# A two-layer streaming encoder: the first layer's input normalised and projected in two halves of the tokens, with shift rows and sums of squares on TensorE

## The chip, the cores and the metric

One Trainium2 chip. The program runs on its 8 NeuronCores, which sit on two dies (cores 0 to 3 and 4 to 7). The metric is the device time of the slowest core, in microseconds (us).

## The reference, cut to what matters

Two layers over 1024 tokens of 1024 values, then a final norm. The change touches only the start of the first layer, up to the queries, keys, values and forget gates:

```python
mod = c_act @ ada_w[l] + ada_b[l]                     # c_act = silu(c)
sh1, sc1, g1, sh2, sc2, g2 = jnp.split(mod, 6, axis=-1)
h = _modulate(x, norm1_g[l], sh1, sc1)                # rmsnorm(x) * g * (1 + sc1) + sh1
...
proj = h @ w_in                                       # q, k, v and 16 gate columns z
logf = jax.nn.log_sigmoid((proj[..., 3 * D_ATT:] + b_f).astype(jnp.float32))
F = jnp.cumsum(logf, axis=1)
s = s + Fi[..., None] - F_k[:, :, None, :]            # s = q k^T / 8, masked, then softmax
```

## The kernel before

Each core owns 128 tokens and computes everything that these need in a window of 1024 tokens that ends with them. No core talks to another. Values lie with the 1024 features on partitions, as 8 blocks k of 128 (`KT = 8`), and tokens along the free dimension. To keep accuracy each operand of a matmul is split into a high part (rounded to fp32r) and a low part (the rest), and a product is three matmuls: high by high, high by low, low by high (`three`). `H[:, k, 0]` and `H[:, k, 1]` are the high and low part of the normalised input.

SyncE (SP) issues the loads in the order of its program. The weights of the input projection come as tiles of 512 KB into two raw buffers (`rawA`); ScalarE or GpSimd makes the high part and GpSimd the low part (`split`). The rows of the modulation matrix `ada_w` come in pairs (a scale row and a shift row for block k) into a ring of six (`ada_raw0`).

The start stage runs thus. ScalarE squares X, VectorE adds the squares (`ssA`), TensorE sums them over partitions with two matmuls against `mean_w` (L576), ScalarE makes `rstdA`. Then for each block k VectorE takes the dot products of two rows with `cb` = silu(c) broadcast (`row_dot`, L1201), makes the coefficient (L1224) and `tnA = X * rstdA` (L1234); ScalarE makes `hfA` and the rounded high part (L894, L895); GpSimd subtracts them for the low part (L543) and between these splits the weight tiles (L525); TensorE then adds block k to the first six operations (`FIRST_OPS`): the gate columns z for both halves of 512 tokens, the query pair 0 for its 258 tokens, the key pair 0 for both halves, and values for one of eight groups of 128 tokens. After block 7 it does the other seven value groups, and between them the scores of the first two units. All matmuls of projections and scores are recorded at L561. The gates go through ScalarE and VectorE to the bias rows, these out to DRAM and back broadcast (`bias<-scratch_f`).

Then come 48 units of attention (16 heads by three row blocks of 86). A unit n is: the transposes of unit n (L644), part a of its fillers, the scores of unit n + 2 (L561, L627), part b, in each third unit the values (`banks<-PT,V`), and part c. Fillers are steps (operation o, block k) of the projections still to come, dealt out over the units. On VectorE a unit is the low part of the turned weights (L1295), maxima (L1276), and one or two further rows of `ada_w` (L1201), all in one fixed order. When the last filler is done (`pj_ps` reaches OPS), SP starts the loads of the next stage's weights into `rawB`, since these lie over H; GpSimd splits them (L525), and the rest of the program hangs on it: output projection, ConvFFN, and the second layer.

## Time and profile before

| | us |
|---|---|
| time before, median of 3 runs | 884.24 (883.12 to 894.01) |
| span of the profiled execution, slowest core (core 3) | 899.1 |
| spans of its other cores | 875.7 to 897.6 |
| TensorE busy in that span | 791.3 (88%) |
| VectorE, GpSimd, ScalarE busy | 565.8, 426.0, 423.6 |

"PE busy" is time in which a matmul was running, not TensorE at its peak. "PEclk" is the clock granted to TensorE as a share of 2.4 GHz. DVE is VectorE, ACT ScalarE, POOL GpSimd, PEld the loading of weights into TensorE. The profiled execution took longer than the median; its cores differ mainly behind the attention stage, where the granted clock differs.

### The profile page before, as it was taken

What the parts mean: (1) busy time and instruction counts of PE and PEld (TensorE: products, weight loads), DVE (VectorE), ACT (ScalarE), POOL (GpSimd) and SP (SyncE); (2) the same over time, 40 slices, a digit from 0 to 9 for tenths busy, and PEclk for the clock granted to TensorE, in tenths of its full rate; (3) what the DMA queues carried; (4) which work ended last, traced back from release to release, by engine and by line L of the source; (5) the groups of instructions that cost most, each with busy time, mean ns of one, the idle gap of its engine ahead of it and who ended that gap; (6) DMA issues with size and microseconds to landing.
All of it is one profiled execution on the core that took longest, in us unless ns stands there. A gap on an engine that the chain in (4) does not pass through costs nothing.

```text
span 899.1 us, 14897 instructions; the slowest of 8 cores (875.7 to 899.1 us)
## 1 busy us (share of the span) xinstructions
PE 791.3 (88%) x5620; PEld 733.4 (82%) x5620; DVE 565.8 (63%) x1155; ACT 423.6 (47%) x795; POOL 426.0 (47%) x515
## 2 busy tenths in 40 slices
PE   0358988998999899987979999999998988999996
PEld 0135877897889779966979999999998988999996
DVE  3793667887787888768359978884543552443401
ACT  4624355555555556654457655554326523322201
POOL 0897544206422432219948999999982000000000
PEclk9988999999999999998989988888888877888899
DMA  8772244656655655538435787678887915787700
GB/s 264 246 223 71 97 121 163 213 184 204 186 177 185 217 198 151 162 83 269 142 117 181 252 252 232 235 244 278 278 266 224 325 52 184 240 268 246 230 1 24
DMA packets 49743, 172.69 MB, mean 192 GB/s; under 512 B 5906, under 2 KB 8338, under 8 KB 49544
## 3 DMA queue, kind: packets, MB, share of 16 engines
q1 hardware_dynamic: 41600, 145.84, 50.4%
q10 hardware_dynamic: 8072, 25.90, 9.8%
q8 instruction: 45, 0.74, 0.3%
q14 instruction: 26, 0.21, 0.1%
HBM read 171.13 MB, written 0.59 MB: 191 GB/s over the span
## 4 chain that ended last, share of the span: by engine, by line
PE 50%; POOL 21%; DVE 13%; issue 8%; ACT 4%; DMA 4%; SPq 0%; DVEq 0%; ACTq 0%; POOLq 0%
PE banks L561 47%; POOL splB L525 14%; POOL splA L525 3%; POOL H L543 2%; DVE banks L1276 2%; DMA z_raw<-in_w_z 2%; PE banks L644 2%; DVE K L1262 2%; DMA ada_raw<-in_ada_t 1%; DVE ada_raw L1201 1%; DVE PT L1295 1%; DVE Q L1257 1%; ACT Pr L948 1%; POOL splA L521 1%; ACT PB L1152 1%
## 5 line engine op out<-in xcount | busy, mean ns | idle before, releaser
L525 POOL TENSOR_TENSOR splB<-rawB,splB 128x256 fp32r<-128x256 f32 x272 | 245.9, 942 | 15.3 <-ACT splB L867 14.7
L1201 DVE CUSTOM_DVE_ANT_0 ada_raw<-ada_raw,cb,modb 128x1024 f32<-128x1024 f32 x112 | 162.8, 1461 | 12.4 <-DMA ada_raw<-in_ada_t 12.0
L561 PE MATMUL banks<-H,splB 128*128 128x258 f32 x1056 | 139.2, 298 | 7.8 <-DVE H L1405 4.5
L561 PEld LDWEIGHTS banks<-H,splB 128*128 128x128 f32 x1056 | 137.6, 210 | 9.5 <-DVE H L1405 4.9
L561 PE MATMUL banks<-H,splA 128*128 128x512 f32 (+1 forms) x576 | 129.3, 371 | 0.0
L521 POOL TENSOR_SCALAR splA<-rawA 128x256 fp32r<-128x256 f32 x80 | 40.8, 534 | 182.6 <-PE banks L561 182.2
L561 PEld LDWEIGHTS banks<-H,splA 128*128 128x128 f32 x576 | 96.9, 198 | 16.3 <-issue 1.0
L948 ACT ACTIVATE Pr<-banks,nm 86x1024 f32<-86x1024 f32 x48 | 53.4, 1113 | 96.5 <-DVE nm L1278 96.5
L561 PE MATMUL banks<-H2B,rawC 128*128 128x130 f32 x704 | 95.3, 309 | 2.5 <-DVE H2B L1401 1.9
L561 PEld LDWEIGHTS banks<-H2B,rawC 128*128 128x128 f32 x704 | 94.9, 224 | 2.9 <-DVE H2B L1401 2.1
L867 ACT ACTIVATE splB<-rawB 128x1024 fp32r<-128x1024 f32 x71 | 74.2, 1052 | 41.3 <-DVE mods L1201 31.3
L561 PE MATMUL banks<-splA,H 128*128 128x256 f32 x672 | 89.8, 284 | 2.0 <-DVE V L1267 2.0
L561 PEld LDWEIGHTS banks<-splA,H 128*128 128x128 f32 x672 | 84.1, 190 | 4.4 <-DVE V L1267 2.4
L525 POOL TENSOR_TENSOR splA<-rawA,splA 128x256 fp32r<-128x256 f32 x92 | 79.6, 896 | 1.8
L561 PE MATMUL banks<-hid,splB 128*128 128x256 f32 x528 | 71.1, 304 | 0.5 <-POOL splB L525 0.5
L561 PEld LDWEIGHTS banks<-hid,splB 128*128 128x128 f32 x528 | 70.6, 220 | 0.9 <-POOL splB L525 0.9
L1358 DVE SCALAR_TENSOR_TENSOR X<-banks,mods,X 128x258 f32<-128x258 f32 (+3 forms) x32 | 13.3, 418 | 90.7 <-PE banks L561 90.7
L1276 DVE CUSTOM_DVE_ANT_0 banks<-banks,bias 86x1024 f32<-86x1024 f32 x48 | 58.7, 1224 | 11.5 <-PE banks L627 7.6
L561 PE MATMUL banks<-K,Q 128*86 128x512 f32 x192 | 54.2, 405 | 3.6 <-ACT Pr L948 1.9
L1077 ACT ACTIVATE cG<-banks,conv_s 128x256 f32<-128x256 f32 (+1 forms) x44 | 22.4, 510 | 61.4 <-PE banks L561 61.4
L1295 DVE TENSOR_TENSOR PT<-banks,PT 128x688 fp32r<-128x688 f32 x48 | 41.9, 872 | 13.0 <-ACT PT L964 11.9
L1024 ACT ACTIVATE sq<-X 128x258 f32<-128x258 f32 (+3 forms) x32 | 11.7, 365 | 79.9 <-DVE X L1358 70.7
(140 smaller groups left out, 1214.1 us busy)
## 6 DMA issues: line engine op xcount, KB each, us to landing
rawC<-in_w_stream SPq DMA_DIRECT2D x82, 512.0 KB, 5.4
rawB<-in_w_stream SPq DMA_DIRECT2D x78, 512.0 KB, 5.1
ada_raw<-in_ada_t SPq DMA_DIRECT2D x65, 512.0 KB, 4.4
ada_raw<-in_ada_t ACTq DMA_DIRECT2D x31, 512.0 KB, 5.0
rawA<-in_w_stream SPq DMA_DIRECT2D x24, 512.0 KB, 5.0
ada_raw<-in_ada_t SPq DMA_DIRECT2D x8, 1024.0 KB, 10.3
bias<-scratch_f ACTq DMA_DIRECT2D x16, 512.0 KB, 4.8
X<-in_x_t SPq DMA_DIRECT2D x4, 1024.0 KB, 14.9
```

What stands on the lines that cost most here:

```text
L521: last = pool.tensor_scalar(to[:, 0, q], raw[:, q], 1.0, 1.0, ALU.mult, ALU.mult)
L525: last = pool.tensor_tensor(to[:, 1, q], raw[:, q], to[:, 0, q].bitcast(F32), ALU.subtract)
L543: last = pool.tensor_tensor(H[:, k, 1, q], hfA[:, k % 2, q], H[:, k, 0, q].bitcast(F32), ALU.subtract)
L561: last = pe.matmul(dst, stat, mov, start=start, stop=stop)
L644: last = pe.transpose(bank(b + kt // 4, kt % 4 * QR, kt % 4 * QR + QR), Pr[0:QR, n % 2, kt * P:kt * P + P], id_f[0:QR, 0:QR])
L867: A(split_slot(t)[:, 0], raw, ACT.Copy).then_inc(w_hiA, 1)
L948: A(Pr[0:QR, n % 2, :], PS[0:QR, 2 * (n % 2):2 * (n % 2) + 2, :].rearrange("p a b -> p (a b)"), ACT.Exp, bias=nm[0:QR, n % 2:n % 2 + 1], a ...
L1077: A(dst, bank(i % 4, CONV, CONV + m_out), ACT.Identity, scale=par[:, 2:3], bias=par[:, 3:4]).then_inc(cv0, 1)
L1201: V_.tensor_tensor_reduce(raw, raw, cb[:], 1.0, modb[:, b:b + 1], ALU.mult, ALU.add, mods[:, b:b + 1]).then_inc(ada_step, 1)
L1262: last = V_.tensor_tensor(K[64:128, slot, e, cols], PS[64 * e:64 * e + 64, b, :], K[0:64, slot, e, cols].bitcast(F32), ALU.subtract)
L1276: V_.tensor_tensor_reduce(s, s, bias[h % 2][0:QR], 1.0, NEG, ALU.add, ALU.max, mx[0:QR, i:i + 1]).then_inc(s_max, 1)
L1295: V_.tensor_tensor(low, PS[:, b:b + 2, 0:4 * QR].rearrange("p b (i q) -> p b i q", q=QR), high.bitcast(F32), ALU.subtract).then_inc(pt_lo, 1)
```

## The change

X is loaded as two halves of the tokens, XB (tokens 512 to 1023) and XA (0 to 511), and the first two weight tiles are issued ahead of it. XB goes through the whole start stage first, XA follows while TensorE is working on operations that need XB alone. Sums of squares are no longer added on VectorE: TensorE takes each 512-wide square block into an accumulating f32 matmul (`mean_square`). The shift rows leave VectorE: their part of `ada_w` is stored transposed in blocks, and TensorE makes each with 8 f32 matmuls of one column against `cc` (silu(c) as a column) (`shift_row`); ScalarE adds the bias. VectorE makes `tnA = X * coef * rstdA` and the low part itself; `hfA` and the low parts on GpSimd are gone. The operations before the first unit are 16 where they were 13: query and key pair 1 are among them. The rest are dealt over the same 40 units. The gates use Abs on ScalarE and are done per half. Buffers and banks are laid out anew (`splE` has two slots, six tiles may be split early). The diff, cut to its core:

```diff
-START_OPS = 2 + 3 + KT
-FIRST_OPS = 6
+FIRST_OPS = 5
+SQUARES_OP = 6
+THEN_OPS = 9
+TAIL_OPS = 11
+START_OPS = 16
...
+    ops = [("z", 0, 1, None), ("q", 0, 0, t), ("k", 0, 1, t + 1)] + [("v", 0, i, t + 2) for i in (4, 5, 6, 7)]
+    ops += [("k", 1, 1, t + 4), ("q", 1, 0, t + 5), ("z", 0, 0, None), ("k", 0, 0, t + 1)]
+    ops += [("v", 0, i, t + 2) for i in range(4)] + [("k", 1, 0, t + 4)]
...
+    for s in range(3 * UNITS):
+        while o < OPS and done * 3 * FILL_UNITS < total * (s + 1) and (k < KT - 1 or earliest(o) <= s):
+            units[s // 3][s % 3].append((o, k))
+            done += op_cost(o)
+            o, k = (o, k + 1) if k + 1 < KT else (o + 1, 0)
...
+            def load_first(k):
                 slot = 2 * k % ADA_RING
                 if 2 * k >= ADA_RING:
-                    sp.wait_ge(ada_step, 2 * k - ADA_RING + 2)
+                    sp.wait_ge(ada_step, k - ADA_RING // 2 + 1)
+                    sp.wait_ge(mv_ps, k - ADA_RING // 2 + 1)
                 sp.dma_start(ada_raw0[:, slot:slot + 2],
                              ada_t[2 * k:2 * k + 2].rearrange("b p k -> p b k")).then_inc(ada0_in[k], 16)
-                if k == 0:
-                    sp.dma_start(z_raw[:], w_z).then_inc(z_in, 16)
+            sp.dma_start(z_raw[:], w_z).then_inc(z_in, 16)
+            load(0)
+            load(1)
+            for j in range(4):
+                sp.dma_start(XB[:, 2 * j:2 * j + 2], x_t[1, :, 2 * j:2 * j + 2]).then_inc(xB_in[j], 16)
+            load(2)
+            load_first(0)
+            load_first(1)
+            load(3)
+            for k in range(2, KT):
+                load_first(k)
+            for j in range(2):
+                sp.dma_start(XA[:, 4 * j:4 * j + 4], x_t[0, :, 4 * j:4 * j + 4]).then_inc(xA_in[j], 16)
...
+            sp.wait_ge(f_done, 2)
...
-            split(0)
...
-                pool.wait_ge(hA_hi, k + 1)
-                for q in QUARTERS:
-                    last = pool.tensor_tensor(H[:, k, 1, q], hfA[:, k % 2, q], H[:, k, 0, q].bitcast(F32), ALU.subtract)
-                last.then_inc(hA_lo, 1)
-            for t in range(SPL_A + 1, T_Q_B):
+            for t in range(T_Q_B):
...
+            def mean_square(half, k):
+                pe.wait_ge(sqA_done, (1 - half) * KT + k + 1)
+                pe.matmul(bank(SUM_BANK_A), mean_w[:], sqA[:, k % 2], start=k == 0, stop=k == KT - 1).then_inc(sqA_used, 1)
+            def shift_row(k):
+                if k >= KT:
+                    return
+                pe.wait_ge(ada0_in[k], 16)
+                for j in range(KT):
+                    last = pe.matmul(bank(MV_BANK, k, k + 1), ada_raw0[:, (2 * k + 1) % ADA_RING, j * P:j * P + P], cc[:, j:j + 1],
+                                     start=j == 0, stop=j == KT - 1)
+                last.then_inc(mv_ps, 1)
...
+            pe.wait_ge(set_done, 1)
+            for k in range(KT):
+                mean_square(1, k)
+            pe.wait_ge(cact_done, 1)
+            shift_row(0)
...
                 pe.wait_ge(hA_lo, k + 1)
-                if k == 0:
-                    pe.wait_ge(rsA, 1)
                 for o in range(FIRST_OPS):
                     project(o, k)
-            for o in range(FIRST_OPS, START_OPS):
+                    if o == 1:
+                        shift_row(k + 1)
+            for o in range(FIRST_OPS, THEN_OPS):
+                for k in range(KT):
+                    project(o, k)
+                    if o == SQUARES_OP:
+                        mean_square(0, k)
+            for k in range(KT):
+                pe.wait_ge(hA_lo, KT + k + 1)
+                for o in range(THEN_OPS, TAIL_OPS):
+                    project(o, k)
+            for o in range(TAIL_OPS, START_OPS):
                 for k in range(KT):
                     project(o, k)
...
+            def square_half(half):
...
+                    x, signal = (XB, xB_in[k // 2]) if half else (XA, xA_in[k // 4])
+                    act.wait_ge(signal, 16)
+                    if (1 - half) * KT + k >= 2:
+                        act.wait_ge(sqA_used, (1 - half) * KT + k - 1)
+                    A(sqA[:, k % 2], x[:, k], ACT.Square).then_inc(sqA_done, 1)
...
+            def root_half(half):
+                n = 2 - half
+                act.wait_ge(sqA_used, n * KT)
+                r = rstdA[:, half * HALF:half * HALF + HALF]
+                A(r, bank(SUM_BANK_A), ACT.Ln, bias=eps_s[:]).then_inc(rtA, 1)
+                act.wait_ge(rtA, n)
+                A(r, r, ACT.Exp, scale=-0.5).then_inc(rsA, 1)
...
+            def input_high(half, k):
+                act.wait_ge(tnA_done, (1 - half) * KT + k + 1)
+                A(H[:, k, 0, half * HALF:half * HALF + HALF], tnA[:, k % 2], ACT.Identity,
...
+            w_high(0)
+            act.wait_ge(mod_in, 16 * 3)
+            A(cc[:], cc[:], ACT.Silu).then_inc(cact_done, 1)
+            w_high(1)
+            act.wait_ge(c_in, 16)
+            A(cb[:], cb[:], ACT.Silu).then_inc(cact_done, 1)
+            square_half(1)
+            nc.scalar.preload_act_table_set(ROOT_TABLE)
+            act.wait_ge(set_done, 1)
+            root_half(1)
+            w_high(2)
...
+                act.wait_ge(mv_ps, k + 1)
+                A(mods[:, M_SH1 + k:M_SH1 + k + 1], bank(MV_BANK, k, k + 1), ACT.Identity,
+                  bias=modb[:, M_SH1 + k:M_SH1 + k + 1]).then_inc(shA_done, 1)
+                act.wait_ge(shA_done, k + 1)
+                input_high(1, k)
                 if k == 1:
...
-                A(hfA[:, k % 2], tnA[:, k % 2], ACT.Identity, scale=a, bias=b)
-                A(H[:, k, 0], tnA[:, k % 2], ACT.Identity, scale=a, bias=b).then_inc(hA_hi, 1)
-                if k in (0, 2):
-                    w_high(2 + k // 2)
+                    w_high(3)
...
+            def gates(half):
+                A(l, z, ACT.Abs, bias=bf_s[0:NH, 0:1]).then_inc(z_abs, 1)
+                act.wait_ge(z_abs, n + 1)
+                A(l, l, ACT.Exp, scale=-1.0).then_inc(z_a, 1)
+                act.wait_ge(z_a, 2 * n + 1)
+                A(l, l, ACT.Ln, bias=one_s[0:NH]).then_inc(z_a, 1)
...
+            gates(1)
+            square_half(0)
+            root_half(0)
+            for o in range(1, SQUARES_OP + 1):
...
+            store_gates(1)
+            for k in range(KT):
+                input_high(0, k)
+            for o in range(SQUARES_OP + 1, THEN_OPS):
+                project_high(o)
+            gates(0)
+            for o in range(TAIL_OPS - 1, START_OPS):
+                project_high(o)
+                if o == TAIL_OPS + 1:
+                    store_gates(0)
+                if o == TAIL_OPS + 2:
+                    act.wait_ge(f_out, 16 * 2)
                     load_bias(0)
...
-            for k in range(1, KT):
-                dve.wait_ge(sqA_done, k + 1)
-                if k > 1:
-                    dve.wait_ge(ssA_done, k - 1)
-                V_.tensor_tensor(ssA[:], sqA[:, 0] if k == 1 else ssA[:], sqA[:, k % 2], ALU.add).then_inc(ssA_done, 1)
...
+            def scale_row(k):
                 dve.wait_ge(ada0_in[k], 16)
-                for i in range(2):
-                    row_dot(ada_raw0[:, (2 * k + i) % ADA_RING], 2 * k + i)
+                row_dot(ada_raw0[:, 2 * k % ADA_RING], 2 * k)
...
+            def scaled_input(half, k):
+                dve.wait_ge(coefA_done, k + 1)
+                dve.wait_ge(rsA, 2 - half)
+                if (1 - half) * KT + k >= 2:
+                    dve.wait_ge(hA_lo, (1 - half) * KT + k - 1)
+                V_.scalar_tensor_tensor(tnA[:, k % 2], (XB if half else XA)[:, k], coef[:, k:k + 1],
+                                        rstdA[:, half * HALF:half * HALF + HALF], ALU.mult, ALU.mult).then_inc(tnA_done, 1)
+            def input_low(half, k):
+                dve.wait_ge(hA_hi, (1 - half) * KT + k + 1)
+                h = H[:, k, :, half * HALF:half * HALF + HALF]
+                V_.scalar_tensor_tensor(h[:, 1], tnA[:, k % 2], mods[:, M_SH1 + k:M_SH1 + k + 1], h[:, 0].bitcast(F32),
+                                        ALU.add, ALU.subtract).then_inc(hA_lo, 1)
+            scale_row(0)
             for k in range(KT):
-                first_rows(k)
-                if k == 0:
-                    dve.wait_ge(rsA, 1)
-                if k >= 2:
...
-                V_.tensor_tensor(tnA[:, k % 2], X[:, k], rstdA[:], ALU.mult).then_inc(tnA_done, 1)
...
+                scaled_input(1, k)
+                if k + 1 < KT:
+                    scale_row(k + 1)
+                input_low(1, k)
...
+                V_.tensor_tensor_scan(lf_sum[0:NH, cols], zl[0:NH, cols], zb[0:NH, cols], 0.0, ALU.add,
+                                      ALU.subtract).then_inc(z_sum, 1)
...
+                    V_.tensor_tensor(lf_end[0:NH], total, lf_sum[0:NH, T - 1:T], ALU.add).then_inc(z_min, 1)
...
+            gates(1)
+            for o in range(1, SQUARES_OP + 1):
                 project_low(o)
...
+            for k in range(KT):
+                scaled_input(0, k)
+                if k:
+                    input_low(0, k - 1)
+            input_low(0, KT - 1)
+            for o in range(SQUARES_OP + 1, THEN_OPS):
+                project_low(o)
+            gates(0)
+            for o in range(TAIL_OPS - 1, START_OPS):
+                project_low(o)
```

The order of the instructions shows three places. First VectorE, one block k in the start stage. Before (the two ISA rows of 1024 are the scale and the shift row):

```order
L1201 ISA ada_raw_67,mods<-ada_raw_67,cb,modb 128x1024
L1201 ISA mods 128x1
L1201 ISA ada_raw_67,mods<-ada_raw_67,cb,modb 128x1024
L1201 ISA mods 128x1
L1224 SCALAR_TENSOR_TENSOR coef<-mods,gain 128x1
L1234 TENSOR_TENSOR tnA<-X,rstdA 128x1024
```

Now, for a block of XB:

```order
L1318 SCALAR_TENSOR_TENSOR tnA<-XB,coef,rstdA 128x512
L1288 ISA ada_raw_65,mods<-ada_raw_65,cb,modb 128x1024
L1288 ISA mods 128x1
L1310 SCALAR_TENSOR_TENSOR coef<-mods,gain 128x1
L1324 SCALAR_TENSOR_TENSOR H<-tnA,mods,H 128x512
```

One row of 1024 went, and the low part (L1324) came, behind the scale row of the next block. Second TensorE, from its first instruction on. Before:

```order
L576 MATMUL banks<-ssA,mean_w 128x512 x2
L561 MATMUL banks<-H,z_w 16x512 x6
L561 MATMUL banks<-H,splA 128x258 x3
L561 MATMUL banks<-H,splA 128x512 x6
L561 MATMUL banks<-splA,H 128x256 x3
```

Now, where the rows of `splE` are value groups:

```order
L612 MATMUL banks<-sqA,mean_w 128x512 x8
L620 MATMUL banks<-cc,ada_raw_65 128x1 x8
L597 MATMUL banks<-H,z_w 16x512 x3
L597 MATMUL banks<-H,splA 128x258 x3
L620 MATMUL banks<-cc,ada_raw_65 128x1 x8
L597 MATMUL banks<-H,splA 128x512 x3
L597 MATMUL banks<-splE,H 128x256 x6
```

The shift row of block k + 1 stands inside the step of block k, behind z and q. Third TensorE, the end of the start stage, as it is now (three value groups, scores 0, a value group, scores 1, then key pair 1 and the transposes of unit 0):

```order
L597 MATMUL banks<-splE,H 128x256 x72
L597 MATMUL banks<-K,Q 86x512 x4
L671 MATMUL banks<-causal_r,id_r 86x258
L597 MATMUL banks<-splE,H 128x256 x24
L597 MATMUL banks<-K,Q 86x512 x4
L671 MATMUL banks<-causal_r,id_r 86x258
L597 MATMUL banks<-H,splA 128x512 x24
L688 MATMUL banks<-id_f,Pr 128x86 x8
```

Before, one value group stood where the 24 matmuls of the key pair stand now.

## Rows read from the trace of the kernel before

**Rows 1.** Cores: span and mean granted TensorE clock.

```profile
core 3: 899.1 us, clock 0.905
core 5: 876.2 us, clock 0.962
```

**Rows 2.** Windows: stretch, PE, PEld, DVE, ACT, POOL busy us (instructions), PEclk, DMA, GB/s.

```profile
0.00:41.84 41.84, 3.75 (x4) 1.18 (x5) 22.79 (x29) 22.89 (x21) 16.71 (x19) 1.00 0.80 252
41.84:89.77 47.93, 34.05 (x144) 22.90 (x145) 29.10 (x35) 17.65 (x19) 42.09 (x39) 0.86 0.49 157
89.77:117.33 27.56, 22.91 (x180) 21.67 (x178) 18.46 (x37) 11.28 (x28) 15.96 (x23) 1.00 0.24 79
117.33:395.90 278.57, 266.05 (x1808) 232.93 (x1808) 221.12 (x440) 157.20 (x277) 90.82 (x137) 0.98 0.55 174
```

**Rows 3.** Waits of PE, 0 to 117 us: total, times, longest.

```profile
PE banks L561 <- POOL H L543: 27.2, 4, 13.3
PE banks L576 <- DVE ssA L1184: 24.8, 1, 24.8
```

**Rows 4.** Timeline: start, us, engine, line, what, xcount [idle before <- releaser].

```profile
24.58 1.28 DVE L1201 CUSTOM_DVE_ANT_0 ada_raw<-ada_raw,cb,modb 128x1024 f32<-128x1024 f32 x1
24.81 3.75 PE L576 MATMUL banks<-ssA,mean_w 128*128 128x512 f32 x4 [24.81 <-DVE ssA L1184]
28.66 1.11 ACT L886 ACTIVATE rstdA<-banks,eps_s 128x1024 f32<-128x1024 f32 x1
32.16 1.24 ACT L894 ACTIVATE hfA<-tnA,mods,coef 128x1024 f32<-128x1024 f32 x1 [1.29 <-DVE tnA L1234]
...
33.72 1.73 DVE L1201 CUSTOM_DVE_ANT_0 ada_raw<-ada_raw,cb,modb 128x1024 f32<-128x1024 f32 x1
...
35.98 1.21 DVE L1234 TENSOR_TENSOR tnA<-X,rstdA 128x1024 f32<-128x1024 f32 x1
...
101.66 1.59 DVE L1318 SCALAR_TENSOR_TENSOR bias<-lf_sum,pad_s 16x1024 f32<-16x1024 f32 x1
...
117.33 0.81 PE L644 MATMUL banks<-id_f,Pr 86*128 86x86 f32 x8 [2.66 <-ACT Pr L957]
```

**Rows 5.** Timeline of PE: z steps slow and fast, values, transposes, keys.

```profile
50.36 2.60 PE L561 MATMUL banks<-H,z_w 128*16 128x512 f32 x6 [2.45 <-POOL H L543]
...
86.29 1.55 PE L561 MATMUL banks<-H,z_w 128*16 128x512 f32 x6
87.67 1.91 PE L561 MATMUL banks<-H,splA 128*128 128x258 f32 x9
...
89.77 1.60 PE L561 MATMUL banks<-splA,H 128*128 128x256 f32 x12
91.21 1.60 PE L561 MATMUL banks<-splE,H 128*128 128x256 f32 x12
...
384.44 0.76 PE L644 MATMUL banks<-id_f,Pr 86*128 86x86 f32 x8
385.00 1.63 PE L561 MATMUL banks<-H,splA 128*128 128x512 f32 x6
```

**Rows 6.** Windows of the f32 matmuls from rawC, late in the program.

```profile
850.00:860.00 10.00, 10.00 (x92) 10.00 (x92) 1.00 0.16 59
```

**Rows 7.** DMA issues, 0 to 90 us: count, KB each, median us to landing.

```profile
cb<-in_c_row ACTq DMA_DIRECT2D x1, 512.0 KB, 8.3
gain<-in_gains ACTq DMA_DIRECT2D x1, 24.0 KB, 11.9
```

**Rows 8.** Groups of POOL and DVE: count, busy us, mean ns, idle before.

```profile
L525 POOL TENSOR_TENSOR splA<-rawA,splA 128x256 fp32r<-128x256 f32 x92 | 79.6, 896 | 1.8
...
L1262 DVE TENSOR_TENSOR K<-banks,K 64x512 fp32r<-64x512 f32 x32 | 22.1, 690 | 9.1 <-ACT K L932 8.6
...
L1531 DVE SCALAR_TENSOR_TENSOR Y<-X,gain,rstd 128x128 f32<-128x128 f32 x8 | 2.2, 348 | 1.5 <-ACT rstd L1038 1.5
```

**Rows 9.** Waits of PE, 117 to 396 us: total, times, longest.

```profile
PE banks L561 <- DVE PT L1295: 9.0, 6, 3.1
```

267 lines of the change are left out of this document (117 added, 150 removed).

## The prediction

> **What bounds the kernel now.** I read the spans of the cores first: they run from 876.2 us at a granted clock of 0.962 to 899.1 at 0.905 [rows 1]. The windows by stage then show where the change acts. There are three stretches ahead of 395.9 us [rows 2]: up to the first H step (41.84) TensorE is busy for 3.75 us; from there to 89.77 GpSimd is busy for 42.1 of 47.9 us and TensorE for 34.1; the rest of the start stage ends at 117.33 with the transposes of unit 0; and the units with fillers last 278.6 us, of which TensorE is busy for 266.1. The waits of TensorE say the same: 24.8 us for the sum of squares and 27.2 in four waits for low parts made on GpSimd [rows 3]. So the start is bound first by loading and summing X, then by the chain through GpSimd, and the units by TensorE's own work. Behind 395.9 the next weights are loaded and split only when the last filler is done, so whatever is won before that point moves the end by as much, and nothing is changed behind it. The sum is therefore: by how much does the last filler end before 395.9?
>
> **Prices.** In the upper state of the clock six z matmuls of 512 columns step on in 1.38 us (86.29 to 87.67), so 0.23 each; twelve of 256 in 1.44, 0.12 each, and I take 0.12 for 258 too [rows 5]. Behind a wait the six took 2.60 instead of 1.55 [rows 5]. An f32 matmul is recorded as two; the two of L576 took 3.75 us [rows 4], 1.9 each, in the lower state. In the upper one, 92 records of 128 columns fill 10 us [rows 6], 0.109 each, so a matmul of 512 columns costs 2 x 4 x 0.109 = 0.87. A shift row is 16 records of one column, which no row shows. What is left of each is the load of 128 weight columns: 0.07 by the eight f32 transposes (0.56 us, 384.44 to 385.00) [rows 5], at most the 0.109 of [rows 6]. That is 1.1 to 1.75 us a shift row; I take 1.4. On VectorE a 1024-wide product is 1.21 us, and a scale row 1.28 (1.73 beside GpSimd, the bound) [rows 4]. A 512-wide pass is 0.69 by the K rows, and a scalar_tensor_tensor 0.35 at 128 columns [rows 8], so 0.75 at 512; half of the 1.59 of [rows 4], 0.8, is the bound. ScalarE's 1024-wide activation with scale and bias is 1.24 [rows 4]; I take 0.8 for half of it.
>
> **The change, step by step.**
> First low part. cb is now fourth in its queue. It landed 8.3 us after its issue, gain, behind it, 11.9 [rows 7]; I put cb at 12 us, between 9 and 14. With the Silu the first square is ready at 13.7. Eight sums on TensorE are two at 1.9 and six at 0.87, 9.0 us: 22.7 (28.9 if all eight are slow). X itself is no longer what ends last: XB is half of the 4 MB that kept TensorE waiting until 24.8. The root at half width (half of 1.11, twice, with its fixed part: 1.3), the high part of tile 2 (1.1), bias and high part (1.1), and the low part behind VectorE's second scale row give 28.5 (27 to 34). Before it was 41.8. Gain here 13.
>
> XB's eight steps. The chain from one low part to the next is now z and q (0.69 + 0.36), shift row k + 1 (1.4), the matmul's end (0.2), its bias on ScalarE and a semaphore (0.4), the high part (0.8), the low part (0.75), hops 0.1: 4.7 us, from 4.1 (lower bounds) to 5.1. Queued behind the waiting low part on VectorE is the next product only. VectorE's own work is 0.75 + 1.28 + 0.4 + 0.75 = 3.2 (3.9 beside GpSimd) and TensorE's 1.05 + 1.4 + 0.69 + 0.72 = 3.9, so neither sets the pace; a row pair is 1 MB, 4.2 us even at the 252 GB/s of the first stretch [rows 2], and three are in flight, so loads don't either. I take 4.5 a step, 6.5 for the first, which is in the lower state: last low part at 28.5 + 6.5 + 6 x 4.5 = 62.0, step 8 done at 64.5.
>
> Cover for the second half. Two value groups (2.9 each) and eight sums of XA (8 x 0.87): 77.2. Key and query of pair 1: 5.6 + 2.85, to 85.6. Meanwhile ScalarE makes the root (1.3), then evacuates q, one key half and four values (14 short passes, for which I put 4.6), VectorE follows, and the first low part of XA comes at about 87. Eight steps of 1.45 (two 0.69 to 0.75 passes on VectorE; z and key on TensorE are 1.38): 98.7. Four value groups 11.5, two scores 2.1, the other key half of pair 1 5.6: 117.9. The gate chain (z done at 98, two ScalarE and three VectorE passes, to DRAM and back, maxima, exponential) ends at about 119: before, 14 us lay between the end of the bias row, 101.66 + 1.59, and 117.33 [rows 4], and I keep these 14 behind a bias row at 105. So unit 0 begins at 118.5 where it began at 117.33: the 13 us won at the head are spent on 14 us of added operations, 8 shift rows (11) and the longer sums, 13.9 against 3.75. **Start stage: +1** (bounds -6 to +6).
>
> Units. Query 1 and both halves of key 1 are out: 24 x 0.12 + 48 x 0.23 = 13.9 us of TensorE work, in a stretch where it is busy for 266 of 278.6 us. Against it: VectorE works 221 us there [rows 2]; in a stretch of 265 it would be 82% busy (without the moved low parts, some 4.5 us) where it was 79%, and its fixed order already made TensorE wait 9.0 us in six waits for turned weights [rows 9]. I add 2 us (0 to 6). **Units: -12** (-14 to -8).
>
> Moved at no cost: the weight splits 2 to 5 lie under XB's steps on an otherwise idle GpSimd (tile 4 is landed and split by about 66, and is wanted at 77); without that cover each would cost 4 x 0.90 = 3.6 us for the low part alone [rows 8]. SP's loads of the modulation rows for the units wait for the bias rows now; they are wanted after 121.
>
> Sum: -12 + 1 = **-11 us**. The profiled execution would be 899.1 - 11 = 888; as all of it lies ahead of the stage in which the cores differ in clock, the same 11 come off the median: 884.2 - 11 = **873 us**.
>
> **A rule weighed.** The row of transposes shows 128-column weight loads stepping on every 0.07 us [rows 5]. The Trainium skill, "TensorE: Matmul & The Clock Gate", section "LDWEIGHTS (loading the stationary operand)", gives such a load as its columns over 1.2 GHz, 0.107 us. By it a shift row would be 1.7 us instead of 1.4 and the start some 2 us longer: about 875. The trace, where it has the thing, is below the rule.
>
> **The rivals.**
> A, the start is shorter than the chain I add up: squares begin at 11, a step takes 4.1, and the sums run fast. Then unit 0 begins at 111, the units give 14: -20, 864. For it: the lower price of every row above is a measured one. Against: every one would have to hold.
>
> B, the units don't give back what TensorE is relieved of, because VectorE's order (one or two modulation rows a unit, 1.28 to 1.75 each, waiting for loads that stand behind weight tiles in SP's queue) sets their pace. Then the units lose only 4 to 8: 877 to 881. For it: the longest wait for turned weights is 3.1 us [rows 9]. Against: VectorE has a fifth of the stretch to spare [rows 2].
>
> C, ends on the other side: TensorE stays in the lower state in XB's steps, since each has a wait of 0.5 to 1 us in it. Then z, q and the shift row take 2.5 us more a step, and key and values 1.4 more: 4 us on 6 or 7 steps, +25, and the whole is 884 - 11 + 25 = 898, slower. It decides against the change from 11 us on, 1.6 us a step. For it: before, z took 2.60 behind waits of 2.45 us [rows 5]. Against: the work here is 3.9 of 4.7 us. [...]
>
> D, the change doesn't do what it says: the first low part isn't earlier, since cb, or the load of the rows behind XB, comes after 20 us. +5: 878.
>
> **How the numbers follow.** My own case, -5 to -17: 0.52. A: 0.18. B and D: 0.18. C: 0.12, a third of it beyond 2%. The predicted time is that of the likeliest, 873. The range takes in most of A and B: 861 to 886 leaves out C and the ends of A. Two per cent, about what a measurement of this kernel tells from no change, is 17.7 us, so faster means below 866.6: A, 0.18. Slower means above 901.9: 0.03. Within: 0.79.
>
> **What would show it.** The first H matmul near 28.5, steps of 4.5 with z at 0.23 a matmul; unit 0's transposes at 118.5; the last filler at 385, 266.5 us behind them; from there 503 us as before. Shift rows well over 1.75 us, z at 0.45, or a unit stretch over 272 us would show C or B. The prediction is wrong if the last filler ends before 378 or after 393.

## The result, and the profile after

The changed kernel is slower: 913.6 us, the median of 4 runs (911.2 to 914.5), against 884.8 us before; the ratio is 1.033 (95% interval 1.030 to 1.035). The prediction was 873 us, with a range of 861 to 886. The kernels' times from here on are medians of executions in the faster of two states, since now and then the cores of a die show a lower granted clock and the whole takes some per cent longer.

The cores and the windows by stage come first, the two views that answer to [rows 1] and [rows 2]. The windows are cut at the first product of H (33.70), at the start of the fifth of XB's eight steps (57.14), at the end of those steps, at XA's first step (109.06), at unit 0's transposes (145.65) and at the last filler (428.50).

```profile
core 0: 912.7 us, clock 0.949
core 5: 899.8 us, clock 0.957
```

```profile
0.00:33.70 33.70, 11.95 (x32) 5.55 (x32) 5.48 (x12) 15.06 (x20) 9.28 (x17) 0.95 0.89 254
33.70:57.14 23.44, 22.29 (x124) 18.97 (x124) 12.94 (x21) 4.89 (x9) 5.65 (x6) 0.78 0.43 156
57.14:85.60 28.46, 22.93 (x102) 19.47 (x103) 7.32 (x13) 5.07 (x10) 4.39 (x9) 0.64 0.60 187
109.06:145.65 36.59, 31.35 (x178) 23.70 (x179) 25.39 (x43) 16.46 (x32) 13.29 (x16) 1.00 0.22 73
145.65:428.50 282.85, 255.44 (x1736) 223.74 (x1736) 215.97 (x435) 152.35 (x268) 79.55 (x128) 0.96 0.52 170
428.50:912.70 484.20, 431.09 (x3487) 418.84 (x3486) 275.18 (x613) 214.71 (x453) 259.51 (x301) 0.96 0.65 215
```

The head works as meant: 33.7 us where it was 41.84. Everything behind it is long. The granted clock is 0.64 while XB's last steps run. In the units TensorE has 10.6 us less work than in [rows 2] (255.44 against 266.05), yet the stretch is 4.3 us longer, so its idle time went from 12.5 to 27.4 us. (The granted clock there is 0.96 where it was 0.98, so the work itself fell by somewhat more.) The waits of TensorE and VectorE in the units (total, times, longest), beside [rows 9]:

```profile
PE banks L688 <- DVE O L1406: 12.7, 7, 6.9
PE banks L597 <- DVE PT L1400: 8.8, 7, 2.4
PE banks L688 <- DVE PT L1400: 6.0, 2, 5.7
...
DVE ada_raw L1288 <- DMA ada_raw<-in_ada_t: 22.7, 13, 8.3
```

Two places show where the time went. The first is the turn from XB's fifth step to its sixth: ScalarE's timeline, its DMA issues (ACTq) among it, and then TensorE's.

```profile
55.58 0.72 ACT L950 ACTIVATE H<-tnA,mods 128x512 fp32r<-128x512 f32 x1
55.59 0.50 ACTq L974 DMA_DIRECT2D causal_f<-in_causal  x1
...
60.42 4.76 ACTq L977 DMA_DIRECT2D pad_s<-in_pad  x1
65.23 0.26 ACT L966 ACTIVATE mods<-banks,modb 128x1 f32<-128x1 f32 x1 [8.93 <-issue]
```

```profile
52.34 0.87 PE L597 MATMUL banks<-H,z_w 128*16 128x512 f32 x3 [0.38 <-DVE H L1324]
53.05 0.52 PE L597 MATMUL banks<-H,splA 128*128 128x258 f32 x3
53.41 1.84 PE L620 MATMUL banks<-cc,ada_raw 128*128 128x1 f32 x16
55.11 0.93 PE L597 MATMUL banks<-H,splA 128*128 128x512 f32 x3
55.88 0.87 PE L597 MATMUL banks<-splE,H 128*128 128x256 f32 x6
57.14 0.86 PE L597 MATMUL banks<-H,z_w 128*16 128x512 f32 x3 [0.39 <-DVE H L1324]
...
67.08 1.46 PE L597 MATMUL banks<-H,z_w 128*16 128x512 f32 x3 [5.53 <-DVE H L1324]
68.34 0.85 PE L597 MATMUL banks<-H,splA 128*128 128x258 f32 x3
68.99 3.41 PE L620 MATMUL banks<-cc,ada_raw 128*128 128x1 f32 x16
72.26 1.63 PE L597 MATMUL banks<-H,splA 128*128 128x512 f32 x3
...
74.96 1.48 PE L597 MATMUL banks<-H,z_w 128*16 128x512 f32 x3
...
82.86 1.48 PE L597 MATMUL banks<-H,z_w 128*16 128x512 f32 x3
```

ScalarE ends the fifth high part and issues seven loads of constants, from 55.59 to 65.2; the last takes 4.76 us. I read that as a full queue, since SyncE issued the 2 MB of XA at the same moment (from 55.74); the trace shows only how long the issue took. Only then comes the bias of the shift row that TensorE had ready at about 60. TensorE idles 5.53 us and goes on at the lower clock: its sixth and seventh steps take 7.9 us each (67.08 to 74.96 to 82.86), where a fast one takes 4.80 (52.34 to 57.14). The eighth has no shift row in it. In the kernel before, ScalarE issued the same seven at the same step:

```profile
57.24 1.24 ACT L894 ACTIVATE hfA<-tnA,mods,coef 128x1024 f32<-128x1024 f32 x1 [3.37 <-POOL H L543]
57.28 0.46 ACTq L900 DMA_DIRECT2D causal_f<-in_causal  x1
...
60.58 0.51 ACTq L903 DMA_DIRECT2D pad_s<-in_pad  x1
70.72 1.24 ACT L894 ACTIVATE hfA<-tnA,mods,coef 128x1024 f32<-128x1024 f32 x1 [11.10 <-POOL H L543]
```

There they took 3.8 us and not 9.6, none more than 0.74, and held nothing up: ScalarE had just waited 3.37 us for GpSimd and waited for it again until 70.72.

The second is in the units: SyncE's queue, then VectorE, then TensorE.

```profile
153.26 4.78 SPq L474 DMA_DIRECT2D ada_raw<-in_ada_t  x2
158.09 9.48 SPq L498 DMA_DIRECT2D rawA<-in_w_stream  x3
167.61 14.01 SPq L474 DMA_DIRECT2D ada_raw<-in_ada_t  x5
```

```profile
172.70 1.28 DVE L1288 CUSTOM_DVE_ANT_0 ada_raw<-ada_raw,cb,modb 128x1024 f32<-128x1024 f32 x1 [6.16 <-DMA ada_raw<-in_ada_t]
```

```profile
174.44 0.83 PE L688 MATMUL banks<-id_f,Pr 86*128 86x86 f32 x4 [6.88 <-DVE O L1406]
```

Three weight tiles stand in a row; the third must wait until the first has landed and been split. The modulation row behind them is issued at 167.61, VectorE waits for it 6.16 us with all its later work behind, and TensorE waits 6.88 us for VectorE.

### The profile page after: what moved, and what is told of

Same layout as the page of the kernel before. It is cut to its first block, busy times and chain, and to the rows that moved or that the text cites. A ratio compares the mean times of both kernels' runs of the same rounds, so it can differ in the third digit from the quotient of the medians.

```text
span 912.7 us, 15221 instructions; the slowest of 8 cores (899.8 to 912.7 us)
## 1 busy us (share of the span) xinstructions
PE 796.9 (87%) x5776; PEld 727.1 (80%) x5776; DVE 552.0 (60%) x1154; ACT 421.0 (46%) x818; POOL 377.1 (41%) x483
## 4 chain that ended last, share of the span: by engine, by line
PE 50%; POOL 14%; DVE 14%; issue 8%; ACT 7%; DMA 6%; ACTq 1%; SPq 0%; DVEq 0%; POOLq 0%
PE banks L597 44%; POOL splB L573 13%; DMA ada_raw<-in_ada_t 3%; DVE banks L1381 2%; DVE ada_raw L1288 2%; PE banks L688 2%; PE banks L612 2%; PE banks L620 2%; DMA cb<-in_c_row 2%; DVE Q L1362 1%; DVE K L1367 1%; ACT PB L1246 1%; DMA rawA<-in_w_stream 1%; DVE H L1324 1%; DVE PT L1400 1%
## 5 line engine op out<-in xcount | busy, mean ns | idle before, releaser
L1288 DVE CUSTOM_DVE_ANT_0 ada_raw<-ada_raw,cb,modb 128x1024 f32<-128x1024 f32 x104 | 147.2, 1418 | 48.1 <-DMA ada_raw<-in_ada_t 47.7
L597 PE MATMUL banks<-H,splB 128*128 128x258 f32 x1056 | 131.2, 285 | 13.8 <-POOL splB L573 8.5
L597 PEld LDWEIGHTS banks<-H,splB 128*128 128x128 f32 x1056 | 128.6, 192 | 16.5 <-POOL splB L573 10.4
L597 PE MATMUL banks<-H2B,rawC 128*128 128x130 f32 x704 | 80.9, 278 | 2.7 <-DVE H2B L1509 1.9
L597 PEld LDWEIGHTS banks<-H2B,rawC 128*128 128x128 f32 x704 | 80.6, 194 | 3.0 <-DVE H2B L1509 2.1
L597 PE MATMUL banks<-splA,H 128*128 128x256 f32 x576 | 78.5, 288 | 0.0
L597 PEld LDWEIGHTS banks<-splA,H 128*128 128x128 f32 x576 | 72.9, 193 | 1.6 <-DVE V L1372 0.2
L573 POOL TENSOR_TENSOR splA<-rawA,splA 128x256 fp32r<-128x256 f32 x88 | 69.9, 825 | 6.9 <-ACT splA L925 5.2
L1381 DVE CUSTOM_DVE_ANT_0 banks<-banks,bias 86x1024 f32<-86x1024 f32 x48 | 58.7, 1223 | 15.7 <-PE banks L671 11.0
L1466 DVE SCALAR_TENSOR_TENSOR X<-banks,mods,X 128x258 f32<-128x258 f32 (+3 forms) x32 | 13.4, 418 | 90.1 <-PE banks L597 90.0
L688 PE MATMUL banks<-id_f,Pr 86*128 86x86 f32 x384 | 42.0, 252 | 25.3 <-DVE O L1406 13.0
L688 PEld LDWEIGHTS banks<-id_f,Pr 86*128 86x128 f32 x384 | 36.8, 150 | 31.7 <-DVE O L1406 14.4
L1048 ACT ACTIVATE PT<-banks 128x688 fp32r<-128x688 f32 x48 | 35.7, 744 | 31.6 <-PE banks L688 31.0
```

Of the source, the lines that this page charges most:

```text
L573: last = pool.tensor_tensor(to[:, 1, q], raw[:, q], to[:, 0, q].bitcast(F32), ALU.subtract)
L597: last = pe.matmul(dst, stat, mov, start=start, stop=stop)
L688: last = pe.transpose(bank(b + kt // 4, kt % 4 * QR, kt % 4 * QR + QR), Pr[0:QR, n % 2, kt * P:kt * P + P], id_f[0:QR, 0:QR])
L1048: A(PT[:, 0, :, r * QR:r * QR + QR].rearrange("p (b i) q -> p b i q", b=2), PS[:, turn_bank(n):turn_bank(n) + 2, 0:4 * QR].rearrange("p b ...
L1288: V_.tensor_tensor_reduce(raw, raw, cb[:], 1.0, modb[:, b:b + 1], ALU.mult, ALU.add, mods[:, b:b + 1]).then_inc(ada_step, 1)
L1381: V_.tensor_tensor_reduce(s, s, bias[h % 2][0:QR], 1.0, NEG, ALU.add, ALU.max, mx[0:QR, i:i + 1]).then_inc(s_max, 1)
```

## The experiments

In the table each figure but the time is the median over the eight cores of one profiled run: the first product of H, from it to unit 0's transposes (start), from there to the end of the last filler (units), and from there to the end. The rest never moved (482 to 485 us), so the difference between two kernels lies almost wholly in the first three. The time is that of the slowest core, so a difference of times and the sum of its stages can be some us apart.

| kernel | time, us | first H | start | units | rest |
|---|---|---|---|---|---|
| before | 884.8 | 40.8 | 75.5 | 278.9 | 484.8 |
| after | 913.6 | 32.4 | 108.7 | 283.0 | 483.3 |
| e1 constants behind step 8 | 918.6 | 32.7 | 110.0 | 283.6 | 484.1 |
| e2 shift rows on VectorE | 901.6 | 34.7 | 96.3 | 282.1 | 483.6 |
| e3 one tile between rows | 900.7 | 32.6 | 108.6 | 270.7 | 482.0 |
| e4 row of c first | 913.3 | 33.2 | 106.8 | 283.7 | 483.7 |
| e5 constants at the start | 911.0 | 38.5 | 101.1 | 283.3 | 482.5 |
| e6 = e5 + e3 | 902.0 | 39.1 | 101.0 | 272.6 | 483.3 |
| e7 = e5 + e3 + e2 | 891.8 | 39.5 | 90.1 | 271.2 | 483.6 |
| e8 before, with e3's edit | 883.5 | 40.8 | 76.0 | 279.0 | 484.0 |
| e9 constants behind step 1 | 907.2 | 32.4 | 101.0 | 284.9 | 483.2 |
| e10 = e9 + e3 + e2 | 884.1 | 33.5 | 90.1 | 269.9 | 483.4 |
| e11 = e10, squares first | 890.7 | 37.8 | 91.8 | 270.5 | 482.1 |
| e12 = e11, kept busy | 891.7 | 37.5 | 92.2 | 270.9 | 482.6 |
| e13 = e10 + e14 | 882.7 | 30.3 | 92.6 | 271.2 | 484.0 |
| e14 input first | 909.8 | 27.2 | 108.5 | 283.2 | 483.7 |
| e15 = e13, rows two ahead | 887.1 | 35.9 | 89.4 | 269.1 | 482.5 |
| e16 = e2 + e3 + e14, constants on SyncE | 881.2 | 30.8 | 91.6 | 271.2 | 482.6 |
| e17 = e16 without e2 | 892.9 | 27.9 | 101.1 | 270.9 | 484.2 |

### The units: e3 and e8

e3 changes SyncE's program alone (`due` grows where tiles were loaded before):

```diff
             for n in range(UNITS):
-                for _ in range(sum(dots(n))):
+                for i in range(sum(dots(n))):
                     load_row(sp, j)
                     j += 1
+                    if i == 0 and ahead < due:
+                        load(ahead)
+                        ahead += 1
...
-                        for t in range(ahead, min(T_OUT_A, op_kind(o)[3] + (op_kind(o)[0] == "v") + 1 + AHEAD_A)):
-                            load(t)
-                            ahead = t + 1
+                        due = max(due, min(T_OUT_A, op_kind(o)[3] + (op_kind(o)[0] == "v") + 1 + AHEAD_A))
```

> In the units SyncE's queue issues at most one weight tile between two units' row loads, in place of up to three in a row (the third of which waits until the first has landed and been split: 9.5 us at 158 us, 9.8 at 251, with the row loads behind it). Theory 1, these are what VectorE's 22.7 us of waits for rows and TensorE's longest waits (6.9, 5.7) come from: TensorE's idle time in the units falls from 27.4 to about 15 us as in the kernel before, 913.6 - 12 = 902 us (899 to 906). Theory 2, the idle time comes from how the operations are spread over the units (even shares of 40 units, other order of pairs and values): 912 to 915 us, with the waits <-DVE O and <-DVE PT as long as now.

Measured: 900.7 us, 12.9 less; the units are 12.3 us shorter (283.0 to 270.7), the stages ahead of them as they were. VectorE's and TensorE's waits there in e3, to be held against the rows above:

```profile
DVE ada_raw L1294 <- DMA ada_raw<-in_ada_t: 7.8, 8, 1.6
...
PE banks L603 <- DVE PT L1406: 10.9, 8, 1.9
PE banks L694 <- DVE O L1412: 6.7, 6, 2.2
```

Theory 1 holds: the rows' waits fell from 22.7 to 7.8 us, and TensorE's longest from 6.9 to 2.2. e8 puts the same edit into the kernel before.

> The kernel before with the same edit of SyncE's queue alone (one weight tile between two units' row loads). Theory 1, the wait for rows behind tiles was already there, but small (6.4 us of VectorE's waits, up to two tiles at a time): TensorE's 13.4 us of idle time in the units falls by 2 to 5 us: 881 us (878 to 884). Theory 2, before, the tiles' stalls cost TensorE nothing, and it is the new order of operations that made them long: 884 to 886 us.

Measured: 883.5 us, ratio 1.003 (0.999 to 1.008), no change: theory 2. So the queue order cost nothing where tiles came at most two at a time. What remains is the change's new order of operations, which lets three stand in a row; no run puts the old order into the changed kernel.

### The shift rows: e2

`shift_dot` is the dot product of `scale_row`, over the odd row of the pair.

```diff
-                for j in range(KT):
-                    last = pe.matmul(bank(MV_BANK, k, k + 1), ada_raw0[:, (2 * k + 1) % ADA_RING, j * P:j * P + P], cc[:, j:j + 1],
...
                 if k + 1 < KT:
                     scale_row(k + 1)
+                    shift_dot(k + 1)
```

> The shift rows go back to VectorE as dot products over c's row (1.28 us each), the rest stays. Theory 1, the shift rows on TensorE (1.7 us a step at the fast clock, 3.4 at the slow one) make the steps long: VectorE then has 2 x 1.28 + 2 x 0.75 + 0.3 = 4.4 us a step, so a step takes 4.4 to 4.9 us at either clock; the slow steps (the first and the last three, 7.9 each) lose 3 us each, 913.6 - 12 = 902 us (898 to 906). Theory 2, the steps are bound by the chain over ScalarE and VectorE, to which two dot products a step add as much as the shift row did: 911 to 916 us, with steps of 6 us or more.

Measured: 901.6 us, 12.0 less (theory 1). The start stage is 12.4 us shorter, but the first product 2.3 us later, since VectorE now has two rows to do ahead of it. TensorE's steps:

```profile
49.86 0.87 PE L597 MATMUL banks<-H,z_w 128*16 128x512 f32 x3 [1.29 <-DVE H L1317]
53.79 0.87 PE L597 MATMUL banks<-H,z_w 128*16 128x512 f32 x3 [1.30 <-DVE H L1317]
64.64 1.46 PE L597 MATMUL banks<-H,z_w 128*16 128x512 f32 x3 [8.21 <-DVE H L1317]
```

A step takes 3.93 us and not 4.80, less than the 4.4 to 4.9 expected, although VectorE, which now sets the pace, has 1.3 us more to do in it. TensorE waits 1.3 us in each, and that slack also hides the lower clock: the third step of core 4 had a mean granted clock of 0.60 and still took 3.94 us (45.24 to 49.18). The constants' stall is still there, and longer (8.21 us).

### The constants: e1, e5, e9

The block of seven `act.dma_start` calls is moved and nothing else. e9 is

```diff
-                if k == 4:
+                if k == 0:
                     act.dma_start(causal_f[0:QR], causal).then_inc(causal_in, 16)
```

and e1 has the block behind the loop, ahead of `act.wait_ge(causal_in, 16)`, e5 behind the load of `cb`.

> The seven loads of constants that ScalarE issues behind step 4 of the first eight steps (55.59 to 65.2 in the profile of after, the last one alone 4.76 us) are issued behind step 7. Theory 1, the issues are what holds TensorE there and what drops its clock: the idle 5.53 us ahead of the sixth step goes, and the three slow steps behind it (7.9 us each) take 4.8 as the fast ones do, 5.5 + 3 x 3.1 = 14.8 us in all: 913.6 - 14.8 = 899 us (896 to 903). Theory 2, TensorE's clock falls in these steps with or without the wait, as its row is broken at every step: only 5.5 us go, 908 us. Theory 3, the wait only moves, since the gates and the causal tile then wait for constants that land 13 to 19 us behind their issue: 912 us or more.

Measured: 918.6 us (916.4 at the least), 5 more than after. XB's eighth step now begins 38.8 us behind the first product of H (38.7 as the median of the cores) and not 49.2 (46.4), but ScalarE waits at once for what it has just issued, ahead of XA's squares, and TensorE with it:

```profile
79.56 0.85 ACT L978 ACTIVATE causal_r<-causal_f 86x774 fp32r<-86x774 f32 x1 [9.65 <-DMA valid_s<-in_valid]
```

```profile
83.16 2.07 PE L612 MATMUL banks<-sqA,mean_w 128*128 128x512 f32 x2 [5.57 <-ACT sqA L938]
```

Theory 3. The steps are cured, the wait has moved.

> The same seven loads of constants, issued at the start, right behind the row of c. The run that put them behind step 7 took them out of the steps (49.2 us from the first product of H to the eighth step there in after, 38.8 us without them), and gave the time back where ScalarE waited 9.65 us for them ahead of XA's squares. Theory 1, both are gone now: 10.4 us less, 1 to 3 us lost since 0.6 MB more are loaded ahead of XB and the first rows: 905 us (902 to 908). Theory 2, the wait ahead of the sixth step has another cause (XA's 2 MB and the weight tiles of the same queues), or the start's loads are delayed by what is saved: 911 to 915 us.

Measured: 911.0 us, theory 2, and 6 us more than I took for likely. The start stage is 7.6 us shorter, but the first product is 6.1 us later, since here the issues take up to 4.71 us and ScalarE computes nothing before 18.51:

```profile
7.11 4.15 ACTq L932 DMA_DIRECT2D conv_s<-in_conv  x1
11.28 4.71 ACTq L932 DMA_DIRECT2D valid_s<-in_valid  x1
16.02 2.46 ACTq L933 DMA_DIRECT2D pad_s<-in_pad  x1
18.51 1.28 ACT L925 ACT_TABLE_LOAD   x1 [18.51 <-issue]
```

> As after, with the seven loads of constants issued behind the first step's high half (at about 31.6 us) in place of the fifth's. In after, ScalarE then waits 7.4 us for TensorE, and the queues move 9 GB/s from 35 to 40 us. Theory 1, it is the place of the issues among full queues that costs: they take 3 to 4 us here beside that wait, nothing waits for what they bring, the first product of H stays at 33.7 and the eight steps take the 39 us of the two runs with the constants elsewhere: 913.6 - 10 = 903 us (900 to 906). Theory 2, the queues are the bound whatever ScalarE issues, and a stall shows up elsewhere in these steps: 909 to 914 us.

Measured: 907.2 us, 6.4 less, between the two theories. The start stage is 7.7 us shorter at an unmoved first product; the units give 1.9 back. XB's steps took the 39 us that theory 1 has (38.9 from the first to the eighth), but after's 49.2 was the figure of its slowest core; its median is 46.4. So the place of the issues is worth about 8 us of the start, and the 10.4 expected was read from one core. The clock still drops within these steps in e9, in e1 and e5 too. The windows of e9 (first) and of after from 45 to 50 us (the clock is the third figure from the end) differ in it, though waits in both are of 0.4 us only:

```profile
45.00:50.00 5.00, 4.62 (x27) 4.01 (x28) 2.91 (x6) 0.98 (x2) 0.00 (x0) 0.81 0.56 210
```

```profile
45.00:50.00 5.00, 4.62 (x35) 3.96 (x34) 2.78 (x5) 0.99 (x2) 0.14 (x1) 1.00 0.56 209
```

These are single cores. On four of e9's eight the clock fell in the fifth or sixth step (means of 0.74 to 0.95), in e10, which has the shift rows on VectorE, on none, though TensorE waits 1.3 us in each step there.

### The head: e4, e14, e11

e4 puts the load of `cb` ahead of the three small ones. e14 does that too and undoes "weights load first"; ScalarE makes the high parts of tiles 0 and 1 between the squares:

```diff
-            load(0)
-            load(1)
             for j in range(4):
                 sp.dma_start(XB[:, 2 * j:2 * j + 2], x_t[1, :, 2 * j:2 * j + 2]).then_inc(xB_in[j], 16)
-            load(2)
+            load(0)
+            load(1)
             load_first(0)
             load_first(1)
+            load(2)
```

e11 moves `square_half(1)` up behind `w_high(0)`, ahead of the activations of c.

> The row of c is the first load that ScalarE issues, not the fourth. Theory 1, ScalarE waits 5.0 us for it ahead of the first square (17.27) and everything up to the first product of H (33.70) hangs on the squares: they start 4 to 6 us earlier, but the first scale row's load lands at 24.8, from where 1.28 + 0.3 + 0.75 + 0.72 + 0.75 + 0.3 us lead to the first low half at 29 at the earliest, so the first product is at 29.5 and the end 4 us earlier: 909.5 us (908 to 911.5). Theory 2, the lead is lost again before the units, where TensorE waits for something that the start does not set (the constants' loads, a load of XA): 913 to 914 us.

Measured: 913.3 us, nothing won: theory 2's time, but for another reason than it gives. `cb` landed 5.8 us after its issue, where it was 14.1, but now `gain` landed last (12.7), and ScalarE's activation of `cc`, next in its order, waits for that.

> After, with the part 'weights load first' undone: XB's four loads and the row of c stand ahead of the two weight tiles, and the first pair of row loads ahead of the third tile; ScalarE activates the row of c, squares XB, and makes the two tiles' high parts between the squares. Theory 1, the two tiles ahead of XB are what makes the squares late (XB landed at 15.7 us where 2.1 MB at the 250 GB/s of this stretch would be 8.4 us and the latency): squares from about 10.5 in place of 17.3, the first product of H at 28 in place of 33.7, the end 5 to 6 us earlier: 908 us (906 to 911). Theory 2, the start is bound by the sum of all the loads up to the first pair of rows (5.3 MB), whatever their order: 912 to 915 us.

Measured: 909.8 us. The first product of H is at 27.2, 5.2 us earlier (theory 1); its squares start at 9.5:

```profile
9.48 1.15 ACT L938 ACTIVATE sqA<-XB 128x512 f32<-128x512 f32 x2 [1.33 <-DMA XB<-in_x_t]
```

The squares of after start at 17.27, behind 5.02 us of waiting for `cb`. e14 changes two things at once, the order of the loads and that of ScalarE; e11 (on top of e10) changes only ScalarE's and keeps the tiles first. There XB lands at 15.7 and the squares can't begin earlier, so the two tiles, which aren't wanted before 33 us, are what held XB up. And the activations behind the squares make the first product 4.3 us later:

> As the run before, and ScalarE squares XB ahead of the activations of c and of the second weight tile's high part. Theory 1, the squares hang on their place in ScalarE's order (its 5.0 us of waiting for the row of c stood ahead of them): the root comes 3 us earlier and with it the start: 883 us (880 to 886). Theory 2, XB's own quarters land no earlier (median 14.9 us from an issue at 2.1 to 5.6) and the c row's activation now lies behind the squares, so that the first scale row waits: 886 us or more.

Measured: 890.7 us, theory 2.

### All together: e6, e7, e10, e13, e15, e16, e17, and e12

> The constants at the start, and in the units at most one weight tile between two units' row loads. Theory, the two causes lie in different stages and add up: 8.5 us from the first and 13 us from the second (913.6 to 900.7 by itself): 892 us (889 to 896). Rival, an earlier start only meets the same waits in the units: 898 to 901 us.

> As the run before, and with the shift rows as dot products on VectorE. With the shift rows there a fast step took 3.93 us in place of 4.8 and the eight steps 28 us without the wait for constants, against 49.2 us in after: 913.6 - 21 + 2 - 13 = 882 us (877 to 888), so that the kernel comes back to the one before. Rival, VectorE's two dot products a step wait for their loads instead (the rows of one step are 1 MB, 4 us at the 260 GB/s of this stretch), and the shift rows' part is worth under 5 us: 888 to 892 us.

> The same place of the constants with one weight tile between row loads in the units and the shift rows on VectorE. Against the run with all three that had the constants at the start (891.8 us, first product of H at 39.4 on most cores) the start is 5 to 6 us earlier: 886 us (884 to 889). Rival, the shorter steps leave ScalarE no time for the issues and they stall it as at the fifth step: 889 to 892 us.

Measured: 902.0, 891.8 and 884.1 us. The first two are at the upper end of the ranges of their rivals or just above it (892 and 882 us were expected), because e5 had gained less than they assumed and e6 gained only 9.0 us on e5 (expected 13, of which the units show 10.7); e10 is at the lower end of its range. With its three mendings the changed kernel is where the one before was (884.2 us beside it).

> The same on top of the three edits of e10 (constants behind the first step, one weight tile between row loads, shift rows on VectorE; 884.8 us). Theory 1: the first product of H at 28 to 29, five us earlier than there, and the rest unchanged: 879.5 us (877 to 882), faster than before by some 5 us. Theory 2, as above: 884 to 887 us.

Measured: 882.7 us, ratio to before 0.998 (0.997 to 0.999). That is 3 us short of the 879.5 expected: 3.2 us of the head arrive, but the start behind it is 2.5 us longer. ScalarE's issues, now from 26.43 us on, take 8.8 us where they took 5.7 in e9, and stand in the 8.09 us for which ScalarE is idle ahead of the second high part. But VectorE waits for row loads in the same steps:

```profile
34.11 1.28 DVE L1287 CUSTOM_DVE_ANT_0 ada_raw<-ada_raw,cb,modb 128x1024 f32<-128x1024 f32 x1 [1.98 <-DMA ada_raw<-in_ada_t]
```

> As e13, with VectorE's two dot products of a step made a step earlier. VectorE stood idle for 2.7 us ahead of the first scaled input in e10 and is busy without a break in the steps behind it, so with the second pair of rows landed by then the last low half comes up to 2.7 us earlier: 877.5 us (875 to 881). Rival, the second pair lands after the root, and the first low half waits for it: 881 to 884 us.

Measured: 887.1 us, the rival's reason, and worse than its 881 to 884: the first product waits for the second pair of rows (35.9 us).

> As e13 (882.7 us), with the seven loads of constants in SyncE's queue, behind the last pair of rows and ahead of XA, in place of ScalarE's behind the first step. Theory 1, a full queue stalls only the engine that issues, and SyncE computes nothing: the 8.1 us that ScalarE spent on them (26.4 to 35.3 us) and most of the 6.4 and 6.7 us that the first two steps took there (3.9 to 4.8 otherwise) go: 4 to 5 us less, 878 us (875 to 881). Theory 2, SyncE's queue now holds XA and the tiles back by the 0.6 MB and the wait moves to XA's squares: 881 to 884 us.

> As the run before, with the shift rows back on TensorE (so: the change with only its load order and its queues mended). Theory, each of eight steps takes 4.8 in place of 3.9 us at the fast clock, and the first one or two 7.9 at the slow one: 7 x 0.9 + 3 to 5 = 10 us more than the run before: 888 us (884 to 892). Rival, VectorE's saved dot products give it back, since VectorE is busy without a break in the other form: 880 to 883 us.

In e16 the block stands in SyncE's program, behind the last `load_first` and ahead of XA's loads, as `sp.dma_start`. Measured: 881.2 us, ratio 0.9965 (0.994 to 0.999), the fastest form, though its lead on e13 is within their intervals and theory 1 had 878. ScalarE's stall is gone, yet the first two steps take 7.2 and 4.5 us where they took 5.6 and 6.2 in e13 (medians of the cores), since VectorE still waits for its rows:

```profile
33.41 1.28 DVE L1285 CUSTOM_DVE_ANT_0 ada_raw<-ada_raw,cb,modb 128x1024 f32<-128x1024 f32 x1 [1.37 <-DMA ada_raw<-in_ada_t]
```

So the issues were not what set these steps, and an earlier head meets the row loads instead.

Measured for e17: 892.9 us, just above its range. The two differ in the shift rows alone, 11.7 us. With these on TensorE the start stage is 9.5 us longer and the first product 2.9 us earlier, 6.6 us together; the rest of the 11.7 lies behind the units (1.6) and in which core is the slowest, and isn't explained.

e12 adds six products without use to e11, to keep TensorE from idling:

```diff
             shift_row(0)
+            for _ in range(6):
+                pe.matmul(bank(5), mean_w[:], sqA[:, 1], start=True, stop=True)
```

> As the run before, with six products of the constant 1/D matrix into an unused bank ahead of the first step (work that the result doesn't need). TensorE waits 7.1 us there in the runs with the shift rows on VectorE, and its granted clock is 0.5 in the first steps. Theory 1, the idle stretch is what drops the clock: it stays up, the first step takes 3.9 us and not 4.8 to 7.9: 1 to 3 us less than the run before. Theory 2, the clock falls for another reason or the products delay the first step: the same time or up to 2 us more.

Measured: 891.7 us, 1.0 more than e11 and so theory 2 by the time. But the products ended at 32.3 us, the clock full until there, the wait behind them was still 6.33 us, and its first steps were slow again. So it doesn't decide what brings the clock down.

Against after, the four causes one by one are worth 12.9 (e3), 12.0 (e2), 6.4 (e9) and 3.8 us (e14), 35.1 in sum; e16, which has all four mended, is 32.4 us faster.

## Why the prediction was wrong, point by point

Of the profiled core, unit 0 came 27.2 us later than predicted (145.65 against 118.5) and the units took 16.4 us more (282.9 against 266.5).

- **First low part: 28.5 predicted, 33.7 measured (+5.2).** The direction was right. Rival D had the price, not its condition: the low part did come 8 us earlier than before. `cb` landed 14.1 us after its issue, at 16.3, outside the 9 to 14 I allowed. I took its landing from [rows 7], where it is first in its queue; first again, it landed 5.8 us after its issue with the weight tiles still ahead of XB (e4). XB, at 15.7 in e11, was hardly earlier: I had written that X no longer ends last, and left out the two tiles ahead of it. So the first sum began at 18.0, where I had it at 13.7. The sums took 10.3 us for 9.0.
- **XB's steps: the failed term.** From the first to the eighth, 33.5 us predicted and 49.2 measured (+15.7). A fast step was 4.80 for 4.5, inside its bounds. The shift row in it stepped on in 1.70 us (53.41 to 55.11) for 1.4, and in 3.27 at the lower clock (68.99 to 72.26). I had only the first step slow, at 6.5 us; it took 7.9, the second 6.0 (41.58 to 47.54), the sixth and seventh 7.9 each, 8.4 us more than I had for the clock. And I left ScalarE's seven issues out of the step that they stand in (5.1 us): the engine that used to idle behind GpSimd there had lost that cover.
- **The rule weighed** decides against me. The trace has 1.70 / 16 = 0.106 us a load and column at the full clock, 0.204 at the half; the 0.07 of the transposes in [rows 5] was no price for it. The Trainium skill ("TensorE: Matmul & The Clock Gate", "LDWEIGHTS (loading the stationary operand)") has 0.107 us for a load of 128 columns, and the trace agrees at the full clock.
- **Cover, XA's steps, values, gates**: 25 us predicted from the eighth step to XA's first, 26.2 measured; XA's steps 13.8 for 11.7; the last part 22.8 for 19.8, since the bias rows' way took 17 us and not the 14 of before. +6.3 together, the miss of many small hops, and the mended runs keep it: on the median core the stretches from the eighth step to XA's first and from there to unit 0 take 25.2 and 36.6 us in e2, e10, e16 and e17 alike, 5.3 more than predicted.
- **Units: -12 predicted, +4 measured.** The work did fall, by 10.6 of 13.9 us. That SP's row loads stand under "Moved at no cost" is the second failed step: I asked when the rows are wanted, not what stands ahead of them in SP's queue (e3: 12.9 us). Rival B named exactly this, rows behind weight tiles and VectorE's order, but let the units still give 4 to 8 us; they took 4.
- **Rival C**, the lower clock, was half true: 3.1 us on each of three steps and 1.2 on the second, 10.4 us and not 25. The slow products at 33.7 and 67 us follow waits of 3.7 and 5.5 us. The steps with waits of 0.38 us from 47.5 to 57 us of after ran at the full clock on this core, some such steps of e9 did not, and the fifth and sixth steps of e10, with waits of 1.3 us, did on all cores. So waits of about this length, C's reason, don't by themselves bring it down, and what does stays open. The Trainium skill ("TensorE: Matmul & The Clock Gate", "HAM oscillation — how this bites in real kernels") tells of bursts of about 2 us with waits of about 3 to 5 us for loads between them, behind each of which the clock is low again; the trace agrees behind the two long waits.

B, C's half and D came together. I had given them chances as if one excluded the others, so the range held none of their sums: 873 + 5.2 + 15.7 + 6.3 + 16.4 = 916.6, 3 us from the time measured. With all four mended, e16 has 91.6 us from the first product to unit 0, where 90.0 were predicted, but that is luck. Its eight steps, with the shift rows on VectorE, take 29.8 us for 33.5 and hide that the stretches behind them take 61.8 for 56.5. The plan itself with only its loads and queues mended, e17, takes 101.1 us there, 39.3 of them in the steps. The units take 271.2 us for 266.5 and the first product comes at 30.8 for 28.5, so that 3.6 us of the predicted 11 are left.

## What to carry to other kernels

When a change takes away the engine that a stage waited for, list every instruction that the newly critical engines issue in it, DMA issues and loads for later stages above all: before, they were free under the old wait. Put loads that nothing near waits for into the queue of an engine that computes nothing, and behind what is wanted first (e16, though it won only 1.4 us on e13, within their intervals); and never let several loads that depend on one another's buffers stand ahead of a small one that a busy engine waits for. Mishaps of a change in different stages add up, so the range has to hold their sum.
